# Sorted experts in rising order of rows, with half of the sorting ahead of the first token rows

**Profiler page.** The page is one execution under the profiler, slowest core; times in us unless marked ns, Lnnn a source line. Parts: engine busy times, 40 slices in busy tenths (PEclk is TensorE's granted clock), DMA queues, the critical chain, the costliest instruction groups (busy, mean ns, idle before and its releaser), DMA issues.

```text
span 837.3 us, 13372 instructions
## 1 busy us (share of the span) xinstructions
PE 736.4 (88%) x5060; PEld 414.7 (50%) x5082; DVE 449.9 (54%) x1075; ACT 155.5 (19%) x313; POOL 116.6 (14%) x169
## 2 busy tenths in 40 slices
PE   7999999999999977665899999999899999767664
PEld 4664554585555533422366545547755555323321
DVE  3397788267244553433355977854742466434226
ACT  3214122311121110010121221142012211101003
POOL 0031020010114221110000300200212152210100
PEclk9999999998999988988899999999989999888888
DMA  9942973867999999999992339348879999999993
GB/s 306 315 166 125 374 183 101 290 250 296 405 415 414 367 411 414 414 420 413 384 375 81 151 116 285 106 120 310 304 293 413 412 355 408 416 419 414 414 401 122
DMA packets 90234, 259.12 MB, mean 309 GB/s; under 512 B 29158, under 2 KB 40826, under 8 KB 74490
## 3 DMA queue, kind: packets, MB, share of 16 engines
q1 hardware_dynamic: 82426, 247.01, 77.4%
q0 software_dynamic: 5952, 8.40, 2.9%
q10 hardware_dynamic: 1792, 2.84, 0.9%
HBM read 261.03 MB, written 13.08 MB: 327 GB/s over the span
## 4 chain that ended last, share of the span: by engine, by line
PE 65%; DMA 19%; DVE 7%; SPq 5%; issue 3%; ACT 1%; DVEq 0%; ACTq 0%
DMA ring<-in_moe_w 18%; PE psum L1205 16%; PE psum L852 13%; PE psum L1232 9%; PE psum L861 7%; PE psum L792 5%; PE psum L1049 4%; PE psum L871 2%; SPq L570 1%; PE psum L1261 1%; PE psum L798 1%; PE psum L1088 1%; DMA ring<-in_w_in 1%; PE psum L927 1%; PE psum L1078 1%
## 5 line engine op out<-in xcount | busy, mean ns | idle before, releaser
L1205 PE MATMUL psum<-ring,arena 128*32 128x256 f32 (+1 forms) x1888 | 187.9, 442 | 53.4 <-DMA ring<-in_moe_w 50.7
L1205 PEld LDWEIGHTS psum<-ring,arena 128*32 128x32 f32 (+1 forms) x1888 | 110.4, 139 | 118.4 <-issue 85.3
L852 PE MATMUL psum<-ring,uT 128*128 128x512 f32 x256 | 113.6, 596 | 0.9 <-DVE uT L1445 0.9
L1232 PE MATMUL psum<-ring,arena 128*32 128x512 f32 (+1 forms) x480 | 88.1, 670 | 20.5 <-DMA ring<-in_moe_w 20.5
L2063 DVE TENSOR_TENSOR x<-x,psum 128x512 f32<-128x512 f32 x64 | 41.1, 683 | 65.4 <-PE psum L1261 58.7
L852 PEld LDWEIGHTS psum<-ring,uT 128*128 128x128 f32 x256 | 47.6, 190 | 55.3 <-issue 54.3
L2008 DVE TENSOR_TENSOR arena<-psum,gff 128x512 f32<-128x512 f32 x48 | 32.6, 687 | 72.3 <-PE psum L792 72.3
L861 PE MATMUL psum<-uT,ring 128*128 128x288 f32 x256 | 63.8, 407 | 0.8 <-DMA ring<-in_w_in 0.8
L1232 PEld LDWEIGHTS psum<-ring,arena 128*32 128x32 f32 (+1 forms) x480 | 26.0, 134 | 68.8 <-issue 67.5
L1049 PE MATMUL psum<-ring,mixT 128*128 128x512 f32 x128 | 58.9, 612 | 0.0
L1532 DVE SCALAR_TENSOR_TENSOR cb<-glp,prm,cb 128x256 f32<-128x256 f32 x120 | 55.8, 534 | 0.6 <-DVE hst L1684 0.4
(11 more groups left out here) (382 smaller groups left out, 874.8 us busy)
## 6 DMA issues: line engine op xcount, KB each, us to landing
ring<-in_moe_w SPq DMA_DIRECT2D x178, 1024.0 KB, 14.9
ring<-in_w_in SPq DMA_DIRECT2D x24, 1024.0 KB, 12.9
ring<-in_w_out SPq DMA_DIRECT2D x8, 1024.0 KB, 8.1
y_scratch<-in_w_out SPq DMA_DIRECT2D x1, 2304.0 KB, 17.9
arena<-in_state_ret SPq DMA_DIRECT2D x16, 128.0 KB, 5.4
out<-arena SPq DMA_DIRECT2D x16, 128.0 KB, 2.6
xn_scratch<-rows ACTq DMA_DIRECT2D x4, 512.0 KB, 4.6
mixT<-in_moe_w SPq DMA_DIRECT2D x2, 1024.0 KB, 5.0
```

What stands on the lines that cost most here:

```text
L852: i = pe.matmul(b, uTk[:, k, 128 * t:128 * t + 128], w[:, k, :], start=k == 0, stop=k == KT - 1)
L1205: i = pe.matmul(b[64 * j + n * d:64 * j + n * d + n, 0:FE], xsT[:, u // 2, k, s:s + n], weight13(q, j, k), start=k == 0, stop=k == KT - 1, ...
L1232: i = pe.matmul(b[64 * h + n * d:64 * h + n * d + n, :], hT[:, h, f, n * d:n * d + n], weight2(q, f, j), start=f == 0, stop=f == 1, skip_g ...
```

**Timings so far.**

| what | us |
|---|---|
| median of 3 executions | 836.58 (835.5 to 838.28) |
| profiled execution | 839.26, span 837.3 |
| PE busy | 736.4 (88% of the span) |
| DVE busy | 449.9 (54%) |
| ACT busy | 155.5 (19%) |
| ring loads of expert weights, 178 of 1024 KB | median 14.9 from issue to landing |
| chain that ended last | PE 65%, DMA 19%, DVE 7% |

**Task.**

```python
def hier_moe(x, wg, bg, we, be, w1, w3, w2):
    pg = jax.nn.softmax(xf @ wg + bg, axis=-1)
    g_sel = jnp.argmax(pg, axis=-1)
    ...
    top_v, top_i = lax.top_k(le_sel, TOP_K)
    pe = jax.nn.softmax(top_v, axis=-1)
    eid = g_sel[:, None] * EXPERTS_PER_GROUP + top_i
    gates = jnp.sum(jax.nn.one_hot(eid, N_EXPERTS) * (p_top * pe)[..., None], axis=1)

    def expert(acc, params):
        w1e, w3e, w2e, ge = params
        h = jax.nn.silu(xt @ w1e) * (xt @ w3e)
        return acc + ge[:, None] * (h @ w2e), None
    y, _ = lax.scan(expert, jnp.zeros((B * T, D)), (w1, w3, w2, gates.T))
```

**Change tried.** The 24 sorted experts are ranked smallest first. The 16 small ones take halves 8 to 15, two each, and the eight largest take halves 16 to 23, one each. The order of the loads and what each waits for follows: a load into a half of two experts waits for the half two before it, one into a large half at the end for the half four before it, the last unit's w2 for the unit two before it, and the next layer's projection weights are released half by half. The places of rows use a maximum instead of a minimum and one subtraction more (two operations over 6 elements are added). The first six operations of the sort stand ahead of the first rows' copies, and their temporaries lie in another buffer.

```diff
--- before.py
+++ after.py
@@ -46,8 +46,9 @@
 
 FIXED = 8
 SORTED = NE - FIXED
-WIDE = 16
-NPAIR = WIDE // 2 + (NE - WIDE) // 4
+NARROW = 16
+SHARED = 2 * (NARROW - FIXED)
+NPAIR = NARROW // 2 + (SORTED - SHARED) // 2
 NHALF = 2 * NPAIR
 
 FIRST = FIXED // 2
@@ -162,7 +163,9 @@
 
 def places(e):
 
-    return [e] if e < WIDE else [WIDE + 2 * (e - WIDE), WIDE + 2 * (e - WIDE) + 1]
+    if e < FIXED:
+        return [e]
+    return [2 * e - FIXED, 2 * e - FIXED + 1] if e < NARROW else [NE - NHALF + e]
 
 
 BANK, PER_BANK = {}, [0] * 8
@@ -321,7 +324,7 @@
         onehot = krf[:, 0:192].rearrange("p (t k e) -> p t k e", t=3, k=2)
         rtmp = krf[:, 192:384].rearrange("p (t k e) -> p t k e", t=3, k=2)
         ovcmp = krf[:, 576:576 + OVER * NE]
-        key, total = krf[:, 940:940 + SORTED], krf[:, 1024:1024 + NE]
+        key, total = krf[:, 1136:1136 + SORTED], krf[:, 1024:1024 + NE]
         order, base, wide_count = krf[:, 1056:1056 + SORTED], krf[:, 1080:1080 + SORTED], krf[:, 1104:1104 + NE]
         lgs = krf[:, 832:832 + 3 * (NG + NE)].rearrange("p (t e) -> p t e", t=3)
         masked = krf[:, 1152:1248].rearrange("p (t e) -> p t e", t=3)
@@ -363,7 +366,7 @@
         gate_oh = vf[:, 768:768 + 6 * FIXED].rearrange("p (t k e) -> p t k e", t=3, k=2)
         tok_oh = vf[:, 1104:1104 + 9 * FIXED].bitcast(BF16).rearrange("p (t k v e) -> p t k v e", t=3, k=2, v=3)
 
-        pairs_ = vf[:, 0:SORTED * SORTED].rearrange("p (a b) -> p a b", a=SORTED)
+        pairs_ = krf[:, 384:384 + SORTED * SORTED].rearrange("p (a b) -> p a b", a=SORTED)
         row_oh = vf[:, 576:1344].rearrange("p (t k s) -> p t k s", t=3, k=2)
         unit_oh = vf[:, 1344:1392].rearrange("p (t k u) -> p t k u", t=3, k=2)
         unit_val = vf[:, 1392:1488].rearrange("p (t k v u) -> p t k v u", t=3, k=2, v=2)
@@ -721,31 +724,34 @@
                 results(2)
                 expert2(l, 8)
                 expert2(l, 9)
-                for e in range(12, NHALF):
+                for e in range(10, NHALF):
                     p = e // 2
-                    hidden(e - 4 if e < WIDE else (13, 15)[e % 2] if e < WIDE + 2 else e - 2)
+                    hidden(e - 2 if e < NARROW else (NARROW - 2, NARROW - 1)[(e - NARROW) // 2] if e < NARROW + 4 else e - 4)
                     for q in places(e):
                         expert13(l, q)
-                    if e % 2 == 0 and p > 6:
-                        results(p - 3 if p < WIDE // 2 + 1 else p - 2)
+                    if e % 2 == 0 and p > 5:
+                        results(p - 2 if p < NARROW // 2 + 2 else p - 3)
                         for q in places(e - 2) + places(e - 1):
                             expert2(l, q)
-                results(NPAIR - 2)
+                results(NPAIR - 3)
                 for q in places(NHALF - 2) + places(NHALF - 1):
                     expert2(l, q)
 
 
                 if l + 1 < DEPTH:
-                    hidden(NHALF - 2)
+                    hidden(NHALF - 3)
                     for g in (4, 3, 0):
                         project_in(l + 1, g)
                     load_states(sp, l + 1)
-                    results(NPAIR - 1)
-                    for g in (5, 2, 6, 7, 1):
+                    results(NPAIR - 2)
+                    for g in (5, 2):
+                        project_in(l + 1, g)
+                    hidden(NHALF - 2)
+                    for g in (6, 7, 1):
                         project_in(l + 1, g)
                     load_router(sp, l + 1)
                 else:
-                    hidden(NHALF - 2)
+                    hidden(NHALF - 4)
                     sp.dma_start(gfin, g_fin.partition_broadcast(128)).then_inc(gfin_in, 16)
 
                 sp.wait_ge(idx_ready, l + 1)
@@ -1886,32 +1892,35 @@
                 free(STT(selu[:, 0:FIRST], tok[:, 0, 0:FIRST], 2.0, tab[:, 2, :], ALU.mult, ALU.add), "tab")
                 freed(dve, l, "tab")
                 dve.sem_inc(tok_ready, 1)
+
+                n = SORTED
+                free(dve.tensor_copy(total, cum[:, 3, :]), "cum")
+                freed(dve, l, "cum")
+                do(STT(key, total[:, FIXED:], float(NE), C("iota")[:, FIXED:NE], ALU.mult, ALU.subtract))
+                do(T(pairs_, bc(key.unsqueeze(1), [128, n, n]), bc(key.unsqueeze(2), [128, n, n]), ALU.is_lt))
+                do(dve.tensor_reduce(order, pairs_, AX, ALU.add))
                 full(dve, l, "tabg")
                 free(dve.tensor_copy(sel[:, 0:FIRST], bank("tabg")[:, 0:FIRST]), "tabg")
+                do(T(pairs_, bc(order.unsqueeze(1), [128, n, n]), bc(C("iota")[:, 0:n].unsqueeze(2), [128, n, n]), ALU.is_equal))
+                do(T(pairs_, pairs_, bc(C("iota")[:, FIXED:NE].unsqueeze(1), [128, n, n]), ALU.mult))
 
                 def sort():
 
-                    n = SORTED
-                    free(dve.tensor_copy(total, cum[:, 3, :]), "cum")
-                    freed(dve, l, "cum")
-                    do(STT(key, total[:, FIXED:], float(NE), C("iota")[:, FIXED:NE], ALU.mult, ALU.subtract))
-                    do(T(pairs_, bc(key.unsqueeze(1), [128, n, n]), bc(key.unsqueeze(2), [128, n, n]), ALU.is_gt))
-                    do(dve.tensor_reduce(order, pairs_, AX, ALU.add))
-                    do(T(pairs_, bc(order.unsqueeze(1), [128, n, n]), bc(C("iota")[:, 0:n].unsqueeze(2), [128, n, n]), ALU.is_equal))
-                    do(T(pairs_, pairs_, bc(C("iota")[:, FIXED:NE].unsqueeze(1), [128, n, n]), ALU.mult))
                     do(dve.tensor_reduce(key, pairs_, AX, ALU.add))
                     dve.tensor_copy(by_place, key).then_inc(order_ready, 1)
 
-                    do(S(base, order, float(SLOTS // 2), float(SLOTS // 2 * (WIDE - FIXED) + 2 * OUTSIDE), ALU.mult, ALU.add))
-                    do(S(key, order, float(SLOTS), float(2 * OUTSIDE), ALU.mult, ALU.add))
-                    do(T(base, base, key, ALU.min))
+                    do(S(base, order, float(SLOTS // 2), float(2 * OUTSIDE), ALU.mult, ALU.add))
+                    do(S(key, order, float(SLOTS), float(2 * OUTSIDE - SLOTS // 2 * SHARED), ALU.mult, ALU.add))
+                    do(T(base, base, key, ALU.max))
                     own(T(rtmp6, onehot6[:, :, FIXED:], bc(base.unsqueeze(1), [128, 6, n]), ALU.mult))
-                    do(S(order, order, float(WIDE - FIXED), float(SLOTS // 2), ALU.is_ge, ALU.mult))
+                    do(S(order, order, float(SHARED), float(SLOTS // 2), ALU.is_lt, ALU.mult))
                     do(dve.tensor_reduce(flat, rtmp6, AX, ALU.add))
                     own(T(wide_count[:, FIXED:], total[:, FIXED:], order, ALU.add))
                     own(dve.tensor_copy(wide_count[:, 0:FIXED], total[:, 0:FIXED]))
-                    do(S(row_of, flat, float(2 * OUTSIDE + SLOTS * (WIDE - FIXED)), float(SLOTS // 2), ALU.is_ge, ALU.mult))
+                    do(S(row_of, flat, float(2 * OUTSIDE), float(SLOTS // 2), ALU.is_ge, ALU.mult))
+                    do(S(unit_of, flat, float(2 * OUTSIDE + SLOTS // 2 * SHARED), float(SLOTS // 2), ALU.is_ge, ALU.mult))
                     do(T(wide_rank, rank6, row_of, ALU.add))
+                    do(T(wide_rank, wide_rank, unit_of, ALU.subtract))
                     do(S(row_of, wide_rank, float(SLOTS), float(4 * OUTSIDE), ALU.is_ge, ALU.mult))
                     do(T(flat, flat, rank6, ALU.add))
                     do(STT(flat, flat, float(-2 * OUTSIDE), row_of, ALU.add, ALU.add))
```

**Outcome.** Run time went up by 2.0%.

The changed kernel takes 853.43 us (median of 4, 851.44 to 856.78) against 836.35 us before: ratio 1.0205, interval 1.0166 to 1.0244. It is 17 us slower; 823 us was forecast. The profiled executions differ by less, 837.3 and 849.5 us of span, since that of after was the shortest of its four and that of before (839.26 us) was longer than any of the four behind its median. In these two traces the expert stages, from the first multiplication to the end of the last second one, take 238.0 us (layer 0) and 235.4 us (layer 1) against 231.1 and 230.9 us before; from the end of the first stage to the start of the second it is 178.1 against 178.2 us. So the loss lies in the expert stages, and the altered release of the next layer's projection weights is not part of it.

The account below looks back on a forecast made before the run. In each layer's expert stage TensorE was to set the pace first, the weight transfers later. 2 x (3.1 + 4 - 1) = 12.2 us gained, up to 3 us more from the end: about 823 us, range 814 to 832.

Parts of the forecast that it names:

- small experts in the middle give the queue twice the ring space back per TensorE step: Expert stage: small experts in the middle saturate the weight transfers some 50 us sooner, gaining 3.1 us per layer.
- 4 us per layer from the sort: Stage start: four sort operations move into VectorE's wait for first rows; 1.5 us and most of 2.7 us come back.
- 1 us of TensorE lag per layer at the end: Large pairs last, TensorE and transfers about even: a charge of 1 us per layer against the gains.
- the end no longer waits for the pair before, up to 3 us more: End of the stage: last transfers no longer wait for the pair before, up to 3 us gained beyond the 12.2 us.
- The way in which it might have turned out slower: Large pairs: eight first multiplications at 6.39 instead of 3.66 us, 22 us per layer less gains, about 848 us; slower 0.09.

**Why the prediction was wrong.**

The main cause of the slowdown is that the first half of two experts starves, and the transfers with it. A half (64 slots for token rows) of two small experts needs the matrices w1 and w3 of both, and the second expert's are issued only at 637.65 us of layer 1, when an earlier half has given back their places in the ring of weights, behind loads still under way. They landed 19.4 and 22.0 us later, TensorE idled 10.28 us, and because every ring place was taken the queue issued nothing more until that half's first multiplications were done: 142 GB/s for 12 us, 7.9 us of transfers lost in each layer. With nothing changed but those two loads issued ahead of 2 MB of weights that are needed later, the kernel took 840.1 instead of 853.4 us: 13 of the 17 us. It is the transfer time that counts: with that edit TensorE still waited 9.79 us two halves later, but the transfers ran at 419 GB/s.

- **That small experts in the middle give the queue twice the ring space back per TensorE step and so fill it some 50 us sooner, a gain of 3.1 us per layer: this step failed.** It counted the ring space that a half of two experts gives back, and not that the half must first have twice the weights before it can give anything back. It also took an average for a rate: in the trace before, the 390 GB/s of 655 to 705 us are some 410 GB/s and one gap of 10 us at 294, and the queue had moved 408 to 418 GB/s from 624 us on. In the changed kernel it moved 410 GB/s in the 20 us before the starving half, and loads issued between 629 and 647 us landed 14 to 22 us later. The page before had hinted at it: 14.9 us median from issue to landing of a ring load that takes 1.05 MB / 416 GB/s = 2.5 us by itself (an estimate). The w3 at the same point of the issue order took 20.6 us from issue to landing in the trace before as well; there only the tenth half needed it, and waited 0.73 us, while the ninth, 8.7 us earlier, needed only the expert loaded just before. The Trainium skill (DMA: Bandwidth & Descriptors, section "Queues, rings and completion order") says that on each DMA engine the descriptors of a queue are consumed in the order in which they stand in the queue's own ring, which is not the kernel's ring of weights. The trace agrees as far as landings show it: loads issued at 629.79, 637.65 and 638.10 us landed in that order, 14.5, 19.4 and 22.0 us after issue.
- **4 us per layer from the sort: right where it was measured, not at the end.** The third half ended 4.9 us earlier, without the wait for VectorE and with 3.67 instead of 6.39 us. With the order kept falling and only the sort moved, the kernel took 834.9 us, 0.9983 of before with an interval that holds 1. With the rising order the moved sort was worth 6.8 us of the 9.8.
- **1 us of TensorE lag per layer at the end: mis-sized.** The transfers were over by 830 us and the last second multiplication began at 833.00 us, a lag of at least 3 us. In the kernel with the early loads it was 3.3 us (815 and 818.33 us). That kernel with a little less TensorE work in the last pairs fell from 1.0045 to 0.9976 of the time before, so TensorE's work there does cost time in this order, as the second and smaller term; what the four large pairs last cost in all was not measured by itself. Three large pairs at the end instead of four, with one ahead of the units of four experts, gave 841.3 us, no better than the early loads.
- **That the end no longer waits for the pair before, up to 3 us more: right for the transfers, and not worth anything**, since TensorE is the later one there (the last second multiplication follows no wait for weights).
- **The way in which it might have turned out slower** was that TensorE, starved in the middle, would enter the large pairs at the lower clock and stay there, for about 848 us. TensorE was starved in the middle, but the rest did not happen: the first multiplications of the large pairs take 3.67 us, and the granted clock from 790 to 810 us is 1.00. The slowdown came some 120 us earlier, at the entry to the units of four experts. That 848 lies near the measured 853 is luck.

The order alone, with the sort left where it was, took 860.3 us; the change is thus a loss of 24 us by the order, 7 of which the sort gives back. Not settled: how often the sort's gain is lost in the falling order. Five of ten executions with only the sort moved took 830.6 to 833.2 us, the other five 836.6 to 841.0. In the one trace, of the second group, layer 1 kept 4.6 us of the gain; layer 0 lost it at the tenth half, which waited 3.55 us for a load of 22.5 us from issue to landing and then took 6.32 instead of 3.67 us. There is no trace of the first group, so whether that is the difference stays open.

**What to carry to other kernels.**

When work units of different weight go through one ring, the place to look at is the border between them: the first heavy unit needs all its operands at once, at a moment when the queue is still full of loads for its predecessors. Reckon the landing of its last operand from the bytes that stand ahead of it in the queue, not from an empty queue, and put loads that are needed later behind it; when the order of the work changes, check the order of the loads against it. Where a ring gives places back only when a unit has run, one late operand stops the consumer and then the queue as well. And before an average rate is read as a queue that is not yet full, cut the stretch up: it can be a full queue with one gap.

**What the runs showed of the hardware.**

A wait of TensorE could cost more than its own length, by the work after it. In the kernel with one large pair ahead, a half that had stood idle for 1.86 us took 5.36 us where the half before it took 3.67; the granted clock between 652 and 665 us was 0.87. In the 10.28 us wait of the changed kernel the granted clock had gone to 0.50 (654 to 663 us; the lower of its two levels, 1.2 GHz), and the half of two experts after it took 5.22 us instead of 3.66. Not every wait did this: in the kernel before, a half of two experts that had waited 2.78 us for its weights took 3.66 us. In the changed kernel the 1 MB loads issued between 629 and 647 us, with the queue at some 410 GB/s, landed 14 to 22 us later; the one issued at 666.46 us, when nothing had been issued for 20 us, landed in 4.7 us.

The same kernel before ranged from 832.8 to 840.6 us over 23 executions, so a difference under 0.3% is hard to see here.
